# Two kinds of tokens in the expert layers: 128 gather their rows, 448 stay dense

### Which function is being tuned?

```python
q = (xi @ wq).reshape(blk, PEER_HEADS, 2, PEER_QDIM // 2)
s = jnp.einsum('nhcd,hckd->nhck', q, keys)            # 8 heads, 2 halves, 128 keys
top_s, top_i = lax.top_k(s, PEER_TOPK)                # 16 of 128, per half
cand_s = top_s[:, :, 0, :, None] + top_s[:, :, 1, None, :]
cand_i = top_i[:, :, 0, :, None] * N_KEYS + top_i[:, :, 1, None, :]
sel_s, sel_pos = lax.top_k(cand_s, PEER_TOPK)         # 16 of 256, per head
idx = jnp.take_along_axis(cand_i, sel_pos, axis=-1)
gate = jax.nn.softmax(sel_s, axis=-1)
act = jax.nn.gelu(jnp.einsum('nhkd,nd->nhk', u_tab[idx], xi))
return jnp.einsum('nhk,nhkd->nd', gate * act, v_tab[idx])
```

### What does the change do?

128 prompt tokens (columns 0 to 127) leave the dense path. For each, the 128 chosen rows are fetched: in 128 rounds s (one per head and rank) an indirect DMA from GpSimd brings, for each of the 128 tokens, one on each partition, a row of 2048 numbers, U and V side by side, from a joint table `peer_uv`. VectorE multiplies the U part with the token's features (kept in PSUM, `few_x`) and sums (`dot`), ScalarE takes the gelu and the gate (`liven`), VectorE adds weight times V part to a sum in PSUM (`accumulate`). The other 448 tokens fill one PSUM bank, so each split product is one matmul of 448 columns where it was two of 288.

With it come:
- Selection: the first tile's choices stay in place as gates and row numbers; four tiles are turned. 36 keys are scored here (4 units per tile, 2 in the last) and 28 in the next stage.
- Spreading: 14 batches. One-hot matrices are made for four tokens at once: VectorE compares (both of them), GpSimd multiplies by the gate, ScalarE takes the high part of the U split, VectorE the rest.
- Experts: U is loaded key by key into a ring of 2; stored activations use the memory of the U parts; V is read from the joint table, whose rows are 8 KB, so neighbouring partitions read 1 MB apart; loops are written out on all queues but TensorE's in the experts stage.
- The closing: ScalarE copies the sum of the 128 tokens, TensorE turns it, VectorE adds it to `h`.

```diff
-NTB = T // TB
+D0 = P
+DN = T - D0
+NTB = DN // TB
-SEL_UNITS = 3
-N_SEL = (SEL_UNITS * NT - 1) * UK
+SEL_UNITS = (4, 4, 4, 4, 2)
+N_SEL = sum(SEL_UNITS) * UK
+NPAIR = PH * PK
+ROWS = 3
+FEW_STEPS = [2] * 12 + [3] * 4 + [6] * 15 + [2]
...
@@ Activities.score; score and combine of all_experts change in the same way @@
-                last = multiply_split(pe, lambda a: self.ps[:, j, a, 0:HALF],
-                                      lambda part: self.ut_split[:, k, part, j, cols],
-                                      lambda part, a: self.x[:, part, c, a * HALF:(a + 1) * HALF],
-                                      2, c == 0, c == DC - 1)
+                last = multiply_split(pe, lambda a: self.ps[:, j, 0:DN],
+                                      lambda part: self.ut_split[:, k, part, cols],
+                                      lambda part, a: self.x[:, part, c, D0:T], 1, c == 0, c == DC - 1)
...
@@ spread_gates: VectorE, GpSimd, ScalarE @@
-                        for w in range(4):
-                            dve.tensor_scalar(one_i[:, r % DEPTH, w, :], cst["iota"],
-                                              cols[:, k, 0, 4 * r + w:4 * r + w + 1],
-                                              cols[:, k, 2, 4 * r + w:4 * r + w + 1], ALU.is_equal, ALU.mult)
-                        for w in range(2):
-                            last = hot_j(dve, cols[:, k, 1, :], r, w)
+                        dve.tensor_tensor(one_i[:, r % DEPTH, :, :], iota4, spread(cols[:, k, 0, :], r), ALU.is_equal)\
+                           .then_inc(hit, 1)
+                        dve.tensor_tensor(one_j[:, r % DEPTH, :, :], iota4, spread(cols[:, k, 1, :], r), ALU.is_equal)\
+                           .then_inc(j_ready, 1)
...
+                        pool.tensor_tensor(one_i[:, r % DEPTH, :, :], one_i[:, r % DEPTH, :, :],
+                                           spread(cols[:, tb % 2, 2, :], r), ALU.mult).then_inc(i_ready, 1)
...
                         if r % (NQ4 // UK) == 0:
-                            acts.gelu(act, tb, i, k, r // (NQ4 // UK), first)
+                            acts.gelu(act, tb, r // (NQ4 // UK))
+                            if r and tb + 2 < NTB:
+                                acts.high(act, tb + 2)
...
@@ all_experts, ScalarE @@
+                def liven(s):
+                    k = s % ROWS
+                    act.wait_ge(dotted, s + 1)
+                    act.activation(lively[:, k:k + 1], dots[:, k:k + 1], ACT.Gelu_apprx_tanh).then_inc(livened, 1)
+                    act.wait_ge(livened, s + 1)
+                    act.activation(weights[:, k:k + 1], lively[:, k:k + 1], ACT.Copy,
+                                   scale=few["gates"][:].rearrange("p h k -> p (h k)")[:, s:s + 1])\
+                       .then_inc(weighted, 1)
...
+                def gelus(n):
+                    late = steps(n - 1)[2:]
...
+                        if j < len(late):
+                            liven(late[j])
...
+                        if n + 1 < NJB and c in (4, 6):
+                            liven(steps(n + 1)[(c - 4) // 2])
...
@@ all_experts, GpSimd @@
+                def fetch(s):
+                    if s >= NPAIR:
+                        return
+                    if s >= ROWS:
+                        pool.wait_ge(few_added, s - ROWS + 1)
+                    pool.indirect_dma_start(
+                        uv[:, s % ROWS].rearrange("p a d -> p (a d)"), None, dr["peer_uv"],
+                        bass.IndirectOffsetOnAxis(ap=few["rows"][:, s:s + 1], axis=0)).then_inc(uv_in[s % ROWS], 16)
...
+                        if j < len(late):
+                            fetch(late[j] + 2)
...
+                        if n + 1 < NJB and c in (5, 7):
+                            s = steps(n + 1)[0]
+                            fetch(s + 2 if c == 5 else s + 3)
...
@@ all_experts, VectorE @@
+                def dot(s):
+                    k = s % ROWS
+                    dve.wait_ge(uv_in[k], 16 * (s // ROWS) + 16)
+                    dve.tensor_tensor_reduce(out=uv[:, k, 0, :], in0=uv[:, k, 0, :], in1=few_x, scale=1.0, scalar=0.0,
+                                             op0=ALU.mult, op1=ALU.add, accum_out=dots[:, k:k + 1]).then_inc(dotted, 1)
...
+                def accumulate(s):
...
+                    dve.wait_ge(weighted, s + 1)
...
+                        op = dve.scalar_tensor_tensor(out=few_y[:], in0=uv[:, k, 1, :], scalar=weights[:, k:k + 1],
+                                                      in1=few_y[:], op0=ALU.mult, op1=ALU.add)
+                    op.then_inc(few_added, 1)
+                    dve.drain()
...
+                for n in range(NJB):
+                    few_steps = steps(n)
                     for c in range(DC):
+                        if n:
+                            add(n - 1, c)
                         if c < JB:
+                            weigh(n, c)
+                        elif c % 2 == 0:
+                            dot(few_steps[(c - 4) // 2])
+                        else:
+                            accumulate(few_steps[(c - 4) // 2] - 1)
+                    dve.drain()
+                    for s in few_steps[2:]:
+                        dot(s)
+                        accumulate(s - 1)
...
-    v = z["peer_v"].reshape(2, P, NJB, JB * D)
-    d["peer_v"] = np.ascontiguousarray(v.transpose(0, 2, 1, 3))
+    d["peer_uv"] = np.concatenate([z["peer_u"], z["peer_v"]], axis=2).reshape(2 * NE, 2 * D)
```

More of the change, by code:

```diff
@@ L1323, in select_experts, with units @@
         kept = st.sem("kept")
-        def units(last):
-            return SEL_UNITS - 1 if last else SEL_UNITS
+        def units(t):
+            return range(sum(SEL_UNITS[:t]), sum(SEL_UNITS[:t + 1]))
         with st.block() as block:
@@ L1351, in _, with stage @@
             def _(act):
+                def stage(t):
+                    act.activation(qs[:], q[:, :, t * P:(t + 1) * P], ACT.Copy).then_inc(staged, 1)
                 act.wait_ge(padded, 1)
[L1354 to L1358 removed]
+                stage(0)
+                for t in range(NT):
+                    for u in units(t):
                         for j in range(UK):
[L1360 to L1361 removed]
+                            acts.gelu(act, u, j)
+                        if u == units(t)[0] and t + 1 < NT:
                             act.wait_ge(scored, t + 1)
```

572 lines of the change are left out of this document (284 added, 288 removed).

### Where does the old version spend its time?

The page is one execution under the profiler, slowest core; times in us unless marked ns, Lnnn a source line. Parts: engine busy times, 40 slices in busy tenths (PEclk is TensorE's granted clock), DMA queues, the critical chain, the costliest instruction groups (busy, mean ns, idle before and its releaser), DMA issues. The chain is left out here.

```text
span 6025.1 us, 89442 instructions
## 1 busy us (share of the span) xinstructions
PE 5138.0 (85%) x34370; PEld 4820.4 (80%) x34370; DVE 3011.5 (50%) x6452; ACT 1276.0 (21%) x1972; POOL 1941.1 (32%) x1818
## 2 busy tenths in 40 slices
PE   3348677979979999999968778799797999999997
PEld 2237557769979999999958457777797999999996
DVE  4981532987766633333231532269776664333333
ACT  1110201114421122222210321011343112222221
POOL 1232013005644444333233010400454444343333
PEclk6678669989989999999979776899899999999998
DMA  1001011224455543223211121122345555323321
GB/s 60 0 9 56 15 44 59 95 77 169 179 194 173 178 138 101 99 102 102 67 50 56 57 82 49 59 86 82 130 179 193 180 171 165 108 100 98 101 72 55
DMA packets 321136, 600.82 MB, mean 100 GB/s; under 512 B 11175, under 2 KB 161511, under 8 KB 315080
## 3 DMA queue, kind: packets, MB, share of 16 engines
q1 hardware_dynamic: 316360, 581.77, 28.2%
q0 software_dynamic: 4608, 16.78, 0.9%
HBM read 473.05 MB, written 125.45 MB: 99 GB/s over the span
## 5 line engine op out<-in xcount | busy, mean ns | idle before, releaser
L184 PE MATMUL p1e_y_ps<-p1e_w,p1e_v_parts 128*128 128x288 f32 x6144 | 826.1, 297 | 33.8 <-DVE p1e_w L167 31.6
L184 PE MATMUL p0e_y_ps<-p0e_w,p0e_v_parts 128*128 128x288 f32 x6144 | 826.3, 297 | 33.4 <-DVE p0e_w L167 31.1
L184 PEld LDWEIGHTS p1e_y_ps<-p1e_w,p1e_v_parts 128*128 128x128 f32 x6144 | 823.5, 189 | 34.6 <-DVE p1e_w L167 31.8
L184 PEld LDWEIGHTS p0e_y_ps<-p0e_w,p0e_v_parts 128*128 128x128 f32 x6144 | 823.7, 189 | 34.2 <-DVE p0e_w L167 31.3
L1880 DVE TENSOR_TENSOR h<-h,p1e_y_ps 128x576 f32<-128x576 f32 x256 | 192.3, 751 | 712.3 <-PE p1e_y_ps L184 712.3
L1880 DVE TENSOR_TENSOR h<-h,p0e_y_ps 128x576 f32<-128x576 f32 x256 | 192.1, 750 | 712.0 <-PE p0e_y_ps L184 712.0
L167 POOL TENSOR_TENSOR p0e_v_parts<-p0e_vt,p0e_v_parts 128x512 fp32r<-128x512 f32 x256 | 349.6, 1367 | 474.9 <-ACT p0e_v_parts L162 474.9
L167 POOL TENSOR_TENSOR p1e_v_parts<-p1e_vt,p1e_v_parts 128x512 fp32r<-128x512 f32 x256 | 348.7, 1363 | 476.1 <-ACT p1e_v_parts L162 476.1
L184 PE MATMUL p0e_s_ps<-p_xn,p0e_u_parts 128*128 128x288 f32 x3072 | 412.2, 296 | 0.0
L184 PE MATMUL p1e_s_ps<-p_xn,p1e_u_parts 128*128 128x288 f32 x3072 | 412.2, 296 | 0.0
L184 PEld LDWEIGHTS p0e_s_ps<-p_xn,p0e_u_parts 128*128 128x128 f32 x3072 | 410.5, 189 | 0.0
(11 more groups left out here) (515 smaller groups left out, 8826.6 us busy)
## 6 DMA issues: line engine op xcount, KB each, us to landing
p0e_vt<-peer_v_dram SPq DMA_DIRECT2D x64, 1024.0 KB, 5.6
p1e_vt<-peer_v_dram SPq DMA_DIRECT2D x64, 1024.0 KB, 5.6
gates<-p0g_grid SPq DMA_DIRECT2D x18, 2048.0 KB, 7.3
p0e_gt<-gates SPq DMA_DIRECT2D x32, 1152.0 KB, 10.3
gates<-p1g_grid SPq DMA_DIRECT2D x18, 2048.0 KB, 7.3
p1e_gt<-gates SPq DMA_DIRECT2D x32, 1152.0 KB, 10.2
p0e_ut<-peer_ut_dram SPq DMA_DIRECT2D x16, 2048.0 KB, 14.5
p1e_ut<-peer_ut_dram SPq DMA_DIRECT2D x16, 2048.0 KB, 14.4
```

The costliest lines, as they stand in the source:

```text
L184: last = pe.matmul(out(a), weights(wp).bitcast(F32R), moving(xp, a).bitcast(F32R), start=start and m == 0, stop=stop and m == len(PRODUCTS ...
```

### How fast was the old version?

| | us |
|---|---|
| median of 3 runs | 6021.15 |
| profiled execution, span | 6025.1 |
| TensorE busy | 5138.0 (85%) |
| VectorE busy | 3011.5 (50%) |
| GpSimd busy | 1941.1 (32%) |
| ScalarE busy | 1276.0 (21%) |
| selection, layer 0 | 1050 to 1337 |
| spreading, layer 0 | 1337 to 1738 |
| experts, layer 0 | 1738 to 2998 |
| the same three, layer 1 | 3959 to 5905 |

### Did it help?

New time over old: 0.926, so faster.

The changed kernel takes 5577.1 us (median of four runs, 5566.9 to 5582.8) against 6020.6 beside it: a ratio of 0.926, 95% interval 0.925 to 0.928. The forecast was 5330 with a range of 5155 to 5580. The range held the time at its edge; the forecast was 247 us too low, and its own range (5170 to 5440) missed. The profiled execution has a span of 5578.2.

A forecast was written before the change was run, and what follows sets the result against it. TensorE was taken to bound spreading and experts, VectorE selection. Savings of 248 (experts) and 100 (spreading) less 2 (selection) us per layer, twice, from 6025 gave 5333, less 4 for the median, say 5330; range 5155 to 5580.

The forecast's parts named there:

- its own range: Whole kernel: 5170 to 5440 us if the forecast case itself holds, chance 0.60; the stated range reaches into the transfer case.
- the 18 forecast: Spreading: TensorE has only two buffers, so its third group waits, 12 x 1.5 us = 18.
- ScalarE's copy, which the forecast named: Spreading: the one-hot copy, queued behind the split's first half in every second half batch, is what TensorE waits for.
- The 10 us for a lowered clock: Spreading: 10 us added because TensorE had run slower after a gap of some 2 us.
- the rival with 2.5: Experts: the product-reduce takes 2.5 us and VectorE becomes the bound; 1090 us per layer, 5491 us; chance 0.10.
- over 1110 us per layer: Experts: the forecast is wrong if the stage takes less than 940 or more than 1110 us per layer.
- The straight line between 288 and 512 columns: Product price: 448 columns read off between 133 ns at 288 and 222 ns at 512, giving 197 ns.
- in the first four slots VectorE is 0.4 us slower per slot than TensorE and is covered by the two result buffers: Experts, combining step: weighing slots of 2.75 us; VectorE's whole step, 18.4 us, fits in TensorE's 18.9.
- The 1.1 us per two-row step that stood for the gates: Experts: the single gate buffer costs about 1 us per step, taking a combining step to 20.0 us.
- Transfers set the pace: Experts: transfers bind; V at double time gives 1130 us per layer, 5571 us; chance 0.24 with its queueing form.
- The narrow last rival: Experts: products take 207 ns or more, TensorE losing its clock over short waits; 5440 us; chance within the forecast's 0.60.
- The ring rival: Experts: gathers do not overlap, each row costs its landing plus 2.7 us; decides from 62 us per scoring step; chance 0.04.

The follow-up runs named there:

- e4: The changed kernel with only the first two of the 128 row rounds run in each layer; 5405.3 us.
- e1: The changed kernel with a ring of four gathered-row buffers in place of three, every request one round earlier; 5470.5 us, ratio 0.909.
- e2: The changed kernel with only the first three gathers of each layer made, all reduces and accumulates still run; 5421.3 us.
- e12: e10 with U's first two loads ahead of V and the gates in SyncE's queue; 5426.6 us, ratio 0.9015.
- e9: e1 with V read from a contiguous table in place of the joint one; 5467.1 us.
- e5: e1 with the weighings of scoring steps moved beside the scoring and row rounds spread over the eight combining slots; 5650.6 us.
- e10: e9 with the weighings of scoring steps in slots 0, 2, 4, 6 of the combining and row rounds in the odd slots; 5551.3 us.

### Why was the prediction right and where it was wrong?

**Right.** The direction of the gain and its source: half the products at less than twice the price. Its size was 443 us against 691 forecast. Selection (289 forecast, 287) and spreading (301, 291) held within their bounds. In the spreading TensorE was busy for 245 us (28 x 8.7 = 244 in the forecast). It waited 20.1 us, 12 times up to 1.7, near the 18 forecast; but the releaser that came last was VectorE's one-hot comparison. ScalarE's copy, which the forecast named, ended some 0.2 us before it in the one that I followed (1444.3 against 1444.5), so the number came out right with half of its reason. The 10 us for a lowered clock did not come. The product-reduce took 1.22 us (forecast 1.2), so the rival with 2.5 is out. The first product came 28 us into the experts, as forecast. Gathers cost GpSimd 0.95 us each, and its queue held; none of the 65 issued from 2100 to 2600 us took longer (946 to 954 ns), so a gather held up by VectorE's copies doesn't show in its issue, and whether the landings grew by it no run shows.

**Wrong: the experts, 1011 forecast, 1148 measured.** The prediction had named over 1110 us per layer as the sign that it is wrong, so by its own test it is wrong in this stage, whatever the range of the whole says. The terms of the forecast were 28 + 908 (products) + 59 (rows and gates: 12 x 1.1 + 4 x 2.6 + 16 x 2.2) + 17. In their place the runs give:

- *Products.* 203 ns, not 197: 48 x 19.46 is 934 us, 26 more. The bounds held (194 to 207). The straight line between 288 and 512 columns was too low at 448.
- *The dense part's VectorE slots.* The step that failed is "in the first four slots VectorE is 0.4 us slower per slot than TensorE and is covered by the two result buffers". The slot was to take 2.75 and takes 3.17, as long as the 576-column slot did before, because it is not set by its columns alone: GpSimd's subtractions beside it stayed as they were. The slot of the earlier trace rows already held such a meeting, its multiplication taking 1.24 us where the subtraction of the same size took 0.76, and I scaled it with the columns. The earlier trace rows showed another, and I used it only for GpSimd. In e4, without the rows, combining steps are 21.4 and scoring steps 42.3 against 19.5 and 38.9 of products: 16 x 1.9 + 16 x 3.4 = 85 us, forecast at nothing. This is the largest single miss.
- *The rows.* 1113.9 - 1024.5 = 89 us against 59 for rows and gates. Of these 61 go with the fourth buffer (e1), 18 with the remaining gathers (e2), 11 are the rounds' own work (e4); in layer 1 the three are 55, 24 and 6. The 1.1 us per two-row step that stood for the gates did not come: these steps take 21.3 us with the rows and without them (e4). The landing, forecast at 7 us, is 7.9; with the ring of three the rows cost 47 - 42.3 = 4.7 us per scoring step (2 forecast) and 6.5 per three-row step, where I had seen only VectorE's load and the transfers. A three-row step in e1 takes 23.5 to 26.8 us in place of 27.4 to 28.4, and 23.6 in e2: the third row has less than a step to come.

28 + 934 + 85 + 89 is 1136, and some 12 are left for the ends of the stage: the measured 1148.

**The rivals.** "Transfers set the pace" gave 5571, within 7 us of the measured time, and by another mechanism. Its condition was V at twice its time and engines full. The DMA share is 0.85 in two-row and 0.70 in scoring steps; a pitch of 1 MB adds about 1 us to a load of 5.4, and V contiguous gives 23 us, not over 200; with better queues the same bytes flow at 273 GB/s. Of the stretches shown, the engines are full only in the short one before the first product (0.97, 351 GB/s). That a rival's number is met says nothing for it until its own rows do. The narrow last rival (207 ns and a lost clock, 5440) had the price nearly right and put the clock at 7 us a layer; the clock was lost, but as a consequence of the waits for VectorE (below). The ring rival (every row unoverlapped, 62 us per scoring step) named the right object with the wrong size: it costs 4 to 5 us per scoring step, not 22.

**Left open.** That a slot with GpSimd beside it takes 3.17 us and one without 2.26 is counted and not tried: no run moved or removed GpSimd's subtractions, and none had a third result buffer, which might have covered the same 85 us. Of e12's gain over e9, 41 us, it is shown that alternating the slots with U's loads moved ahead brings it, and read from the steps of layer 0 that it lies in the combining; U's loads moved ahead without the alternation were not run. Why the fourth buffer costs time in e5's order is open too.

### What carries over to other kernels?

When an operand gets narrower, an engine whose operations wait for a neighbour with unchanged work can keep its old pace: VectorE's slot took 3.20 us at 576 columns and 3.17 at 448. Price it from the rows in which that neighbour stands beside it, and count how many do. A ring of buffers for gathered rows is priced first by when its requests leave (after the accumulate of three rounds ago): here one more buffer was worth 107 us, half the bytes 33. So try one more buffer before blaming the transfers, but with the order of work that will stay, for in e5's order the fourth buffer cost 64 us. Whoever moves a consumer must walk down the load queue as well: twice here a load that stood behind another load's wait cost more than 120 us (5650.6 against 5482.7, and 5551.3 against 5426.6, by order of issue alone).

### What did the runs show of the hardware?

After a wait of 3.63 us TensorE's granted clock stood at 0.50, and came back some 4 us later. The changed kernel's stretches after the wait that ended at 2368.55:

```profile
2368.55:2370.50 1.95, 1.95 (x5) 1.78 (x6) 1.78 (x4) 0.00 (x0) 0.00 (x0) 0.50 0.00 0
2370.50:2372.50 2.00, 2.00 (x8) 1.77 (x8) 1.71 (x4) 0.00 (x0) 0.00 (x0) 0.67 0.00 0
2372.50:2374.50 2.00, 2.00 (x12) 1.81 (x11) 1.64 (x3) 0.63 (x1) 1.02 (x1) 1.00 0.00 0
```

The 60 products of that group took 13.94 us (2368.55 to 2382.49) where 60 x 203 ns are 12.2: this wait of 3.6 us was followed by a loss of 1.8 more. Shorter waits went both ways. In e12 the 60 products after a wait of 1.66 us took 12.47, at a clock of 1.00. In e10 those after 1.81 us took 13.80, at 0.61 and 0.54 in the first 4 us (2358.51 to 2362.50), and in e1 those after 1.79 us took 13.81 (from 2373.03). So the length of the wait alone doesn't tell. The granted clock over 2100 to 2600 us is 0.95 in the changed kernel and 1.00 in e4, probably a small part of why the row waits cost more than their own length.
